# A mixture-of-experts layer's first gather reordered, and its first expert product placed ahead of the loop

### What is the reference?

```python
h = layer_norm(DEEPNORM_ALPHA * h + mixed, ln1_g[l], ln1_b[l])
# hier_moe(h, ...)
pg = softmax(t @ rg + rg_b);  pg_top, g_idx = top_k(pg, 1)
le = the EXPERTS_PER_GROUP logits (t @ re + re_b) of group g_idx
pe_top, e_idx = top_k(softmax(le), 2);  pe_top = pe_top / sum(pe_top)
combine = one_hot(g_idx * 4 + e_idx) * (pg_top * pe_top), summed
for e in range(16):
    h_e = silu(t @ wg[e]) * (t @ wu[e])       # 1024 -> 512, twice
    out = out + combine[:, e:e + 1] * (h_e @ wd[e])   # 512 -> 1024
h = layer_norm(DEEPNORM_ALPHA * h + moe, ln2_g[l], ln2_b[l])
```

### What was edited?

The first gather is made in another order: token tile by token tile, rounded part before rest, each of the four chunks in a bank of its own (2, 4, 3, 5). It waits for the dispatch matrix and the parts of one token tile at a time; ScalarE takes all four chunks out one by one, and each has its own semaphore step, which the products wait for one by one too. The rest of the second token tile's first half is made by VectorE, behind `dispatch(0)`, and no longer by GpSimd; GpSimd waits for both second-half rests (`s_h1lo`) before its two memsets, where it waited for the dispatch. The first product of each body stands in front of the loop and at the end of a body that is not the last; the first of all so stands before TensorE's wait for `s_np` and its register loads.

```diff
@@ -236,6 +236,7 @@
 
 
         MERGED_IN = (2, 3, 0, 7)
+        FIRST_IN = (2, 4, 3, 5)
         h1lo = rounded[RING + 2][:, 0:TB * D].rearrange("p (t n) -> p t n", t=TB)
         h1hi = rounded[RING + 2][:, TB * D:2 * TB * D].rearrange("p (t n) -> p t n", t=TB)
 
@@ -624,16 +627,15 @@
                     pool.tensor_tensor(rounded[SLOT[name]][:, c], ring[:, SLOT[name], c],
                                        rounded[ROUNDED_AT[name]][:, c], ALU.subtract).then_inc(s_wlo[name], 1)
 
-            for t in range(TB):
-                pool.wait_ge(s_h1hi, t + 1)
-                pool.tensor_tensor(part_rows(h1lo, t)[:, 0], by_rows(t)[:, 0], part_rows(h1hi, t)[:, 0],
-                                   ALU.subtract).then_inc(s_h1lo0, 1)
-            pool.wait_ge(m_disp, 1)
+            pool.wait_ge(s_h1hi, 1)
+            pool.tensor_tensor(part_rows(h1lo, 0)[:, 0], by_rows(0)[:, 0], part_rows(h1hi, 0)[:, 0],
+                               ALU.subtract).then_inc(s_h1lo0, 1)
+            pool.wait_ge(s_h1lo, TB)
             pool.memset(comb[:, 1, :].bitcast(F32), 0.0).then_inc(m_acc, 2)
             pool.memset(moe_r[:, moe_at[0] - 2 * D:moe_at[0]].bitcast(F32), 0.0).then_inc(m_ylo, 2)
             pool.wait_ge(s_lnA, 1)
             pool.wait_ge(m_wcur, 2)
-            pool.wait_ge(m_xgd, 2)
+            pool.wait_ge(m_xgd, 4)
             for t in range(TB):
                 pool.wait_ge(s_z1, 2 * t + 2)
                 affine(t, acc, ln1p, s_acc)
@@ -922,17 +924,16 @@
             layer1_rounded(0, 1)
             layer1_rounded(1, 1)
 
-            def gathered(b):
-
-                for k in (2 * b, 2 * b + 1):
-                    last = act.activation(xg[:, k, :], bank[:, 2 + b % 2, (k % 2) * 2 * P:(k % 2 + 1) * 2 * P],
-                                          ACT.Identity, bias=gx[:, 1, k:k + 1], scale=gx[:, 0, k:k + 1])
-                return last
-
-            act.wait_ge(m_xg, 1)
-            gathered(0).then_inc(m_xga, 1)
-            act.wait_ge(m_xg, 2)
-            gathered(1).then_inc(m_xgd, 1)
+            def gathered(k, first=False):
+
+                src = bank[:, 2, (k % 2) * 2 * P:(k % 2 + 1) * 2 * P]
+                if first:
+                    src = bank[:, FIRST_IN[k], 0:2 * P]
+                return act.activation(xg[:, k, :], src, ACT.Identity, bias=gx[:, 1, k:k + 1], scale=gx[:, 0, k:k + 1])
+
+            for k in range(FC):
+                act.wait_ge(m_xg if k % 2 else m_x0, k // 2 + 1)
+                gathered(k, True).then_inc((m_xga, m_xgd)[k // 2], 1)
             act.wait_ge(s_re, 1)
             act.activation(rt[:, 8, :, 0:2 * NG + 1], rt[:, 7, :, 0:2 * NG + 1], ACT.Exp).then_inc(s_rex, 1)
             act.wait_ge(s_np, 1)
@@ -943,7 +944,8 @@
                     group = body * (BODY // 2) + j // 2
                     if j % 2 == 0:
                         act.wait_ge(m_xg, group * 4 + 3)
-                        gathered(2).then_inc(m_xga, 1)
+                        gathered(4).then_inc(m_xga, 1)
+                        gathered(5).then_inc(m_xga, 1)
                     act.wait_ge(m_g, it + 1)
                     act.activation(silu_g[:, :], bank[:, 0, :], ACT.Silu).then_inc(m_silu, 1)
                     act.wait_ge(m_hT, it + 1)
@@ -953,6 +955,7 @@
                     if j % 2:
                         act.wait_ge(m_xg, group * 4 + 5)
                         gathered(0).then_inc(m_xga, 1)
+                        gathered(1).then_inc(m_xga, 1)
                     act.wait_ge(m_y, it + 1)
                     act.activation(yhi[:, HALF:D], bank[:, 6, :], ACT.Copy).then_inc(m_yhi, 1)
             act.activation(spare[:, :], ident[:, 0:1], ACT.Sqrt)
@@ -1369,11 +1372,45 @@
                                          stop=(part is ylo))
                     last.then_inc(m_c, 1)
 
-            pe.wait_ge(m_disp, 1)
-            pe.wait_ge(s_h1hi, TB)
-            pe.wait_ge(s_h1lo0, TB)
-            gather(0)
-            gather(1)
+            def gather_first():
+
+                for t in range(TB):
+                    for part, ready in ((h1hi, s_h1hi), (h1lo, (s_h1lo0, s_h1lo1)[t])):
+                        pe.wait_ge(m_disp, t + 1)
+                        pe.wait_ge(ready, t + 1 if part is h1hi else 1)
+                        for k in range(FC):
+                            done = pe.matmul(bank[:, FIRST_IN[k], 0:2 * P],
+                                             part[:, t, k * P:(k + 1) * P],
+                                             disp[:, t].rearrange("p e s -> p (e s)"),
+                                             start=(t == 0 and part is h1hi), stop=(t == TB - 1 and part is h1lo))
+                            if t == TB - 1 and part is h1lo:
+                                done.then_inc(m_xg if k % 2 else m_x0, 1)
+
+            def slot_weights(body, load):
+
+                s = EXPERT_SLOT[load % RING]
+                each = BODY * 6 // RING
+                pe.wait_ge(s_slot[s], body * (32 * each) + FIRST[s] + 32 * (load // RING + 1))
+                return expert_slot(s)
+
+            def expert_part_product(body, j, part):
+
+                group = body * (BODY // 2) + j // 2
+                h = part // 2
+                w = slot_weights(body, 6 * j + part)
+                for k in range(FC):
+                    if part % 2 == 0:
+                        pe.wait_ge((m_xga, m_xgd)[k // 2], group * 4 + 2 * h + k % 2 + 1)
+                    for e in range(2):
+                        c = P * (j % 2) + CAP * e
+                        done = pe.matmul(bank[CAP * e:CAP * e + CAP, part % 2, :], xg[:, FC * h + k, c:c + CAP],
+                                         w[:, e, k * HALF:(k + 1) * HALF],
+                                         start=(h == 0 and k == 0), stop=(h == 1 and k == FC - 1))
+                done.then_inc(PART_USED[part], 1)
+
+            gather_first()
+            pe.wait_ge(m_acc, 2)
+            expert_part_product(0, 0, 0)
             pe.wait_ge(s_np, 1)
             npass = pe.value_load(npass_i[0:1, 0:1], min_val=1, max_val=PASSES)
             def pairs_of_body(body, last):
@@ -1382,23 +1419,16 @@
                     it = body * BODY + j
                     group = body * (BODY // 2) + j // 2
 
-                    def weights(part):
-
-                        load = 6 * j + part
-                        s = EXPERT_SLOT[load % RING]
-                        each = BODY * 6 // RING
-                        pe.wait_ge(s_slot[s], body * (32 * each) + FIRST[s] + 32 * (load // RING + 1))
-                        return expert_slot(s)
-
                     own = disp[:, :, 2 * (j % 2):2 * (j % 2) + 2, :].bitcast(F32)
-                    pe.wait_ge(m_acc, it * 4 + 2)
-                    for part in range(4):
+                    if j:
+                        pe.wait_ge(m_acc, it * 4 + 2)
+                    for part in range(0 if j else 1, 4):
                         if part == 2:
                             if j % 2 == 0:
-                                pe.wait_ge(m_xga, group * 2 + 1)
+                                pe.wait_ge(m_xga, group * 4 + 2)
                                 pe.wait_ge(s_h1lo, TB)
                                 gather(2)
-                                pe.wait_ge(m_xgd, group * 2 + 1)
+                                pe.wait_ge(m_xgd, group * 4 + 2)
                                 gather(3)
                             pe.wait_ge(m_wcur, it * 2 + 2)
                             for t in range(TB):
@@ -1410,18 +1440,7 @@
                                                  wcur[:, t].rearrange("p i e -> p (i e)"),
                                                  start=(t == 0), stop=(t == TB - 1))
                             done.then_inc(m_cT, 1)
-                        h = part // 2
-                        w = weights(part)
-                        for k in range(FC):
-                            if part % 2 == 0 and k % 2 == 0:
-                                pe.wait_ge((m_xga, m_xgd)[k // 2], group * 2 + 1 + h)
-                            for e in range(2):
-                                c = P * (j % 2) + CAP * e
-                                done = pe.matmul(bank[CAP * e:CAP * e + CAP, part % 2, :],
-                                                 xg[:, FC * h + k, c:c + CAP],
-                                                 w[:, e, k * HALF:(k + 1) * HALF],
-                                                 start=(h == 0 and k == 0), stop=(h == 1 and k == FC - 1))
-                        done.then_inc(PART_USED[part], 1)
+                        expert_part_product(body, j, part)
 
                     pe.wait_ge(m_cTo, it + 1)
                     pe.wait_ge(m_ylo, it * 2 + 1)
@@ -1438,7 +1457,7 @@
 
                     def down(half, part):
 
-                        w = weights(4 + part)
+                        w = slot_weights(body, 6 * j + 4 + part)
                         for f in (2 * part, 2 * part + 1):
```

(28 more changed lines are left out.)

### Where does the old version spend its time?

One profiled execution on the slowest core, in us unless ns is written; L12 is line 12 of the kernel. 1 busy time (PEld: TensorE's weight loads), 2 busy tenths in 40 slices (PEclk: granted clock), 3 DMA queues, 4 the chain that ended last, 5 costly groups with the idle time before them and its releaser, 6 DMA issues.

```text
span 463.1 us, 6957 instructions
## 1 busy us (share of the span) xinstructions
PE 442.0 (95%) x2770; PEld 304.5 (66%) x2770; DVE 251.3 (54%) x518; ACT 173.3 (37%) x280; POOL 63.4 (14%) x71
## 2 busy tenths in 40 slices
PE   6999999999999999999989999999999999999890
PEld 6889999999999999998844434443444435442230
DVE  5079959989987776996771413231421413231147
ACT  4176476445575677262662101111132101111035
POOL 8974920000000000000135300000000000000000
PEclk9999999999999999999999999999999999999996
DMA  8993534533555544999869999999999999999952
GB/s 250 306 329 116 183 128 147 181 129 147 181 183 183 183 147 150 402 420 356 359 263 374 405 425 419 421 423 418 422 421 422 420 418 425 422 419 423 420 246 91
DMA packets 39216, 140.96 MB, mean 304 GB/s; under 512 B 6745, under 2 KB 10994, under 8 KB 26897
## 3 DMA queue, kind: packets, MB, share of 16 engines
q1 hardware_dynamic: 37856, 138.72, 77.0%
q10 hardware_dynamic: 752, 1.58, 1.0%
q0 software_dynamic: 576, 0.23, 0.3%
HBM read 139.47 MB, written 1.05 MB: 303 GB/s over the span
## 4 chain that ended last, share of the span: by engine, by line
PE 82%; DMA 8%; SPq 5%; DVE 2%; ACT 1%; issue 1%; DVEq 0%; ACTq 0%
PE bank L1142 20%; PE bank L1420 18%; PE bank L1444 10%; PE bank L1052 6%; DMA ring<-in_expert_w_down_dram 6%; PE bank L1282 5%; SPq L472 5%; PE bank L1023 4%; PE bank L1271 4%; PE bank L1357 3%; PE bank L1367 2%; DMA ring<-in_w_in_dram 2%; PE bank L1263 1%; PE bank L1065 1%; PE bank L1077 1%; PE bank L1174 1%
## 5 line engine op out<-in xcount | busy, mean ns | idle before, releaser
L1420 PE MATMUL bank<-ring,gates 128*64 128x512 f32 x512 | 113.5, 594 | 3.9 <-DMA ring<-in_expert_w_up_dram 2.4
L1142 PE MATMUL bank<-rounded 128*128 128x256 f32 x768 | 95.0, 284 | 0.0
L1142 PEld LDWEIGHTS bank<-rounded 128*128 128x128 f32 x768 | 92.8, 192 | 0.8 <-issue 0.7
L1420 PEld LDWEIGHTS bank<-ring,gates 128*64 128x64 f32 x512 | 35.9, 137 | 72.8 <-issue 66.7
L1444 PE MATMUL bank<-ring,gates 128*64 128x512 f32 x256 | 57.8, 597 | 0.1
L1589 DVE TENSOR_TENSOR rounded<-ring,rounded 128x1024 fp32r<-128x1024 f32 x32 | 37.0, 1217 | 9.3 <-ACT rounded L732 9.3
L1444 PEld LDWEIGHTS bank<-ring,gates 128*64 128x64 f32 x256 | 17.2, 136 | 33.6 <-issue 29.9
L2014 DVE TENSOR_TENSOR rounded<-bank,rounded 128x512 fp32r<-128x512 f32 x16 | 11.1, 691 | 45.6 <-ACT rounded L952 36.4
L732 ACT ACTIVATE rounded<-ring 128x1024 fp32r<-128x1024 f32 x32 | 31.2, 1056 | 4.1 <-PE bank L1052 4.1
L2002 DVE SCALAR_TENSOR_TENSOR gates<-gates,bank 128x512 f32<-128x512 f32 x8 | 6.0, 748 | 48.9 <-PE bank L1420 48.9
L1052 PE MATMUL bank<-rounded 128*128 128x256 f32 x240 | 29.6, 284 | 0.0
(11 more groups left out here) (287 smaller groups left out, 587.5 us busy)
## 6 DMA issues: line engine op xcount, KB each, us to landing
ring<-in_expert_w_gate_dram SPq DMA_DIRECT2D x32, 1024.0 KB, 18.0
ring<-in_expert_w_up_dram SPq DMA_DIRECT2D x32, 1024.0 KB, 18.5
ring<-in_expert_w_down_dram SPq DMA_DIRECT2D x32, 1024.0 KB, 19.8
ring<-in_w_in_dram SPq DMA_DIRECT2D x10, 2048.0 KB, 7.9
ring<-in_w_branch_dram SPq DMA_DIRECT2D x2, 2048.0 KB, 8.0
ring<-in_w_out_dram SPq DMA_DIRECT2D x2, 2048.0 KB, 10.4
ring<-in_w_in_dram SPq DMA_DIRECT2D x3, 1024.0 KB, 14.8
ring<-in_w_in_dram SPq DMA_DIRECT2D x1, 1280.0 KB, 9.4
```

The costliest lines, as they stand in the source:

```text
L1142: last = pe.matmul(bank[:, b, c * T:(c + 1) * T], w[wpart][:, k, at:at + P], hT_part[hpart][:, k, :], start=(k == 0 and hpart == wpart), s ...
L1420: done = pe.matmul(bank[CAP * e:CAP * e + CAP, part % 2, :], xg[:, FC * h + k, c:c + CAP], w[:, e, k * HALF:(k + 1) * HALF], start=(h == 0 ...
```

### How long did it take before?

| | us |
|---|---|
| time, median of 3 | 465.68 (465.43 to 467.22) |
| profiled execution, its time | 464.87 |
| profiled execution, its span | 463.1 |
| busy: TensorE matmul | 442.0 (95%) |
| busy: VectorE | 251.3 (54%) |
| busy: ScalarE | 173.3 (37%) |
| busy: GpSimd | 63.4 (14%) |
| read from device memory | 139.47 MB, 303 GB/s over the span |

### What did the forecast say?

The prediction took the expert-weight transfers, issued after the first product, to bound the end without slack. The product's 2.1 us delay added to 465.7 us gave 467.8 us, range 466.3 to 469.4.

### Faster or slower?

The edit cost 0.66% of the run time.

| | before | after |
|---|---|---|
| time, median of 6 | 465.6 (465.13 to 467.54) | 469.4 (467.69 to 470.02) |
| profiled execution, span | 463.1 | 468.0 |
| ratio | | 1.0066, 95% interval 1.0039 to 1.0092 |

The ratio is not that of the two medians, which would be 1.0082 with six executions of each. By the ratio the changed kernel is slower by 0.66% (0.0066 x 465.6 = 3.1 us). Run again later beside other runs of the kernel before, it gave 1.0048 (1.0028 to 1.0068), so the loss is put at half a per cent to two thirds, with intervals from 0.28% to 0.92%.

The account below looks back on a forecast made before the run.

Parts of the forecast that it names:

- The 2.1 us of delay: Ahead of the first expert product: one more VectorE rest delays GpSimd's memset, so the product begins about 240.4 instead of 238.29.
- 0.8 us if they stood alone: Before the first product: earlier gather, chunk-wise hand-over and moved register loads alone would start it near 237.5 instead of 238.29.
- The end moves with the first product: Next weights are issued only after the first product reads its own; transfers lack slack, so the end moves 2.1 us.
- The 1 us that the prediction thought might be given back between 250 and 260 us: Weight transfers not full between 250 and 260 us might give back about 1 us of the delay.
- the first product's 3.5 us: First expert product on TensorE: its length, half of 7.09 us, was taken as unchanged.
- the strongest way to a slower time: First product: about 3 us of TensorE idling drops the clock to 0.50, adding some 2 us, giving 470 us.
- The likeliest case: Whole kernel: time counted as the same, within the half-per-cent bound, chance 0.52; slower had 0.44, faster 0.04.

### Why the prediction came out right, and what it missed

The main cause of the measured outcome: GpSimd clears a small matrix only after VectorE's two second-half rests, and the first expert product waits for that. This delays the product, and TensorE's idle time in front of it lowers its clock. With that one wait undone the changed kernel took 463.18 us, 0.9946 of the kernel before; with it, 469.4 us, 1.0066, and 467.68 us, 1.0048, when run again.

- **The 2.1 us of delay: right.** The prediction followed the new chain (one more rest of about 1.04 us on VectorE, two rests of 2.08, the memset of 0.31, the product) and set the product 2.1 us later. The start of the product moved from 3.65 us behind the start of the dispatch to 5.76 and 5.77 in the two traces, 2.1 us. The reordered gather and the moved register loads, for which it had allowed 0.8 us if they stood alone, brought 0.6 us with the wait undone (3.04 us behind the dispatch).
- **The end moves with the first product: right.** It was argued that the weight transfers bound the end and have no slack. From the issue of the first refilled buffer's weights to the end of the span, the traces have 221.1 us (before), 221.3 and 221.1 (changed kernel), 220.9 (changed kernel with the wait undone), 221.1 (with TensorE's idle time filled by transposes), 220.4 (with the second token tile's rest back on GpSimd) and 220.9 (kernel before with the wait alone), while that issue ranged from 240.51 to 246.67. So the parts of the change inside the loop cost and gave little. The 1 us that the prediction thought might be given back between 250 and 260 us was not.
- **The clock: the mechanism was named, but left out of the sum.** The sum took the first product's 3.5 us (half of the 7.09 us of 32 matmuls) as unchanged; that step failed. "Half speed over the first product adds some 2 us" stood beside it as the strongest way to a slower time. It happened in both traces of the changed kernel: after 3.1 us of idle time the 32 matmuls took 8.78 us instead of 7.09, 1.7 us more, all of it ahead of the next weights' issue, which came 5.39 us behind the product's start instead of 3.69 in the first of the two. With the idle time filled by 24 transposes the matmuls took 7.09 us and the ratio was 1.0005. The Trainium skill, "TensorE: Matmul & The Clock Gate", Part 1, says that the array runs at 1.2 GHz by default and when idle, and at 2.4 once it is busy, and that the point at which it goes over to 2.4 varies from run to run. The traces show the two levels, 0.50 and 1.00, and that the fall varies too: in one execution of a kernel with the wait alone added, the clock fell near 235 us, ahead of anything that the edit touched, where the kernel before had kept 1.00.
- **A gain was missed.** The prediction took the move of the second token tile's rest from GpSimd to VectorE only as a cost on VectorE. The same move frees VectorE's router chain, where an operation of 40 elements a partition took 1.30 us beside GpSimd's rest and 0.18 us without it: 1.1 us before the dispatch. Put back on GpSimd, the rest brought the long operation back, 1.27 us. The rows for it stood in the trace of the kernel before: the same form takes 0.17 us right behind it.
- **The sum.** 2.1 (delay) + 1.7 (clock) - 1.1 (held-up operation) = 2.7 us, where the prediction had 2.1 alone. Measured were 3.1 us (0.66%) and 2.2 us (0.48%). The two omitted terms pull in opposite directions and mostly cancel; that is luck, and it is why 2.1 us was so near the 2.2 us of the later measurement. The first one, 469.4 us where 467.8 were forecast, lies on the upper end of the range. The likeliest case was put inside half a per cent; in the first comparison the loss was outside, in the second just inside.

What stays open: the early fall of the clock, ahead of everything changed, at 12.8 us in one trace. It goes with a loss of 2.0 us there (0.35 us of waiting for weights, 1.66 us of slower matmuls) and may be in more of the six executions that gave 469.4 us; the traces show only one of them. The mean granted clock over the span points that way: it was 0.984 or 0.985 in five of the six, the traced one among them, which took 468.86 to 470.02 us; the sixth had 0.989 and took 467.69 us, like the later trace that has the fall at the first product alone.

Open too is whether the held-up operation also cost some of the clock. Where it stands, TensorE idles for about 1.5 us in the router chain, and the one fall near 235 us was seen behind that. Of the kernel before, 20 of 35 executions had a mean clock of 0.989 or less (4 of 14 in the later comparison), and its trace, at 0.992, has no such fall; of the two kernels without the long operation and without the fall at the product, 3 of 24 did. Their times were 0.8 and 1.0 us lower against the kernel before than their traces' spans say, which the intervals just allow as chance. No trace of the kernel before at a low clock was taken.

### What carries over to other kernels?

An operation moved to another engine has three prices: its length on the new engine, the waits now chained behind it, and what it did to its old neighbour; look in the trace for a tiny operation that takes seven times its usual time (here 1.30 us instead of 0.18) and ends just behind the other engine's. When an order is changed, follow every semaphore that the first critical operation waits for, even one for a 0.3 us memset. And price an idle gap of TensorE by what runs behind it: here 3.1 us of idle time cost 1.7 us more, and filling it with transposes took that back, while doing away with the gap was worth more (1.0005 against 0.9946).

### What did the runs show of the hardware?

- VectorE's `TENSOR_SCALAR`, 128x40 in float32, from on-chip memory to on-chip memory, took 1.27 to 1.30 us when a GpSimd operation of 1.52 us had begun just before it, and 0.18 us otherwise. The profile shows this as a long operation, not as a wait. A memset of 1.80 us on GpSimd does the same: in the changed kernel a `TENSOR_SCALAR` of 128x8 that began 0.38 us behind it (241.55 and 241.17) took 1.45 us, and the same operation 0.17 us in the kernel before. On the path to the first product only the first of the two counted.
- The clock can fall when work has begun again: in the first trace of the changed kernel the product started at 241.28 and the granted clock of 0.66 in 241 to 242 us puts the fall at about 241.3; in the second it started at 239.41 and the clock fell between 240 and 241 us (0.68), with TensorE busy, and was back at 1.00 from 244.
- The longest single gap does not tell whether the clock will hold. In one execution of the kernel before with the wait alone it fell near 235 us, where TensorE had idled for no more than 1.46 us at a time; the trace of the kernel before kept 1.00 there after 1.48 us, and the changed kernel with the rest back on GpSimd kept it after 2.12 us.
